# Decode's indexer, selection and attention issued between the matmuls of the features' projection

**Profile.** How to read it: one execution, slowest core, us unless ns; L and a number is a source line. 1 busy time by engine, 2 the same in 40 slices (tenths; PEclk the granted TensorE clock), 3 DMA queues, 4 the chain that set the end, 5 groups by cost and what they waited for, 6 DMA issues and landing times. The chain is left out here.

```text
span 3774.3 us, 40390 instructions
## 1 busy us (share of the span) xinstructions
PE 2888.9 (77%) x15241; PEld 1925.6 (51%) x15241; DVE 1912.5 (51%) x3251; ACT 1250.0 (33%) x2088; POOL 419.1 (11%) x518
## 2 busy tenths in 40 slices
PE   6979999999985777776681325778777777777778
PEld 3434444444435777776571314345555555555555
DVE  3320010013226555554127432788988787988942
ACT  0000000011112221221120000477677768577773
POOL 0000000000001142233000310111010000000010
PEclk9999999999997899999555755788888888898889
DMA  3112222111111021111310112765433332232223
GB/s 93 58 48 67 103 92 84 50 39 67 51 50 49 9 57 29 29 29 32 146 46 0 16 37 47 173 170 137 123 95 95 95 82 66 74 89 59 73 73 101
DMA packets 258431, 267.31 MB, mean 71 GB/s; under 512 B 41267, under 2 KB 200691, under 8 KB 252590
## 3 DMA queue, kind: packets, MB, share of 16 engines
q1 hardware_dynamic: 241830, 197.12, 19.7%
q0 software_dynamic: 7872, 60.89, 4.3%
q10 hardware_dynamic: 8544, 6.83, 0.6%
HBM read 200.80 MB, written 63.98 MB: 70 GB/s over the span
## 5 line engine op out<-in xcount | busy, mean ns | idle before, releaser
L368 PE MATMUL ps_f<-hT,w_blk 128*128 128x512 f32 x1792 | 778.2, 595 | 21.9 <-DMA w_blk<-in_w_in 21.9
L368 PEld LDWEIGHTS ps_f<-hT,w_blk 128*128 128x128 f32 x1792 | 338.8, 190 | 444.9 <-issue 422.0
L1427 PE MATMUL ps_a<-kidxT,qi_tile 128*128 128x512 f32 (+3 forms) x1216 | 347.9, 427 | 120.5 <-DVE row_max L1722 76.1
L1538 ACT ACTIVATE relu<-ps_a 128x1024 f32<-128x1024 f32 (+5 forms) x352 | 276.2, 811 | 403.0 <-PE ps_a L1427 274.4
L1645 DVE SCALAR_TENSOR_TENSOR score<-relu,val,score 128x1024 f32<-128x1024 f32 (+5 forms) x330 | 331.1, 1033 | 44.2 <-ACT relu L1538 35.9
L1427 PEld LDWEIGHTS ps_a<-kidxT,qi_tile 128*128 128x128 f32 x1216 | 247.1, 219 | 202.7 <-DVE row_max L1722 95.2
L1450 PE MATMUL ps_a<-ident,logit 128*128 128x128 f32 x1088 | 168.6, 301 | 123.9 <-ACT relu L1538 57.9
L1651 DVE TENSOR_SCALAR_CACHE_REDUCE hit_dve<-score,mids 128x384 bf16<-128x384 f32 (+6 forms) x182 | 255.2, 1402 | 0.3
L1547 ACT ACTIVATE hit_act<-score,mids 128x512 bf16<-128x512 f32 (+6 forms) x182 | 247.1, 1357 | 18.5 <-DVE half_delta L1696 17.5
L1441 PE MATMUL ps_a<-keyT,q_tile 128*128 128x512 f32 (+3 forms) x640 | 205.3, 451 | 60.9 <-ACT probT L1567 34.3
L1722 DVE CUSTOM_DVE_ANT_0 logit<-ps_a,mask_bias 128x1024 f32<-128x1024 f32 (+7 forms) x192 | 170.9, 910 | 143.8 <-PE ps_a L1441 136.8
(11 more groups left out here) (431 smaller groups left out, 4265.5 us busy)
## 6 DMA issues: line engine op xcount, KB each, us to landing
w_out_blk<-in_w_out SPq DMA_DIRECT2D x272, 128.0 KB, 2.8
w_out_blk<-in_w_out SPq DMA_DIRECT2D x136, 256.0 KB, 3.0
featT<-out_stage POOLq DMA_DIRECT2D x28, 1024.0 KB
qi_tile<-featT SPq DMA_DIRECT2D x56, 256.0 KB, 4.6
qi_tile<-feat_low SPq DMA_DIRECT2D x56, 256.0 KB, 5.6
w_blk<-in_w_in SPq DMA_DIRECT2D x24, 512.0 KB
feat_low<-low_stage POOLq DMA_DIRECT2D x12, 1024.0 KB, 8.4
qkv_in<-featT SPq DMA_DIRECT2D x16, 768.0 KB
```

The source lines that it names most:

```text
L368: last = pe.matmul(ps[:, n, :], w_blk[:, u, b, :], hT[:, b, n * 512:(n + 1) * 512], start=(b == 0), stop=(b == KB - 1))
L1427: last = pe.matmul(ps[:, c - c0:e - c0], qi[:, part, h, :], keep["kidxT"][:, c:e], start=part == 0, stop=part == 1)
L1538: act.activation(relu[k % 2][:, 0:c1 - c0], ps_a[place["i", t, h, n] % 3][:, 0:c1 - c0], ACT.Relu).then_inc(S["relu_done"], 1)
```

**Timings so far.**

- Time, median of 3: 3729.12 us (3727.09 to 3772.9)
- The profiled execution's own time: 3776.21 us
- Its span in the trace: 3774.3 us
- Mean granted TensorE clock: 0.86
- PE busy: 2888.9 us (77%)
- DVE busy: 1912.5 us (51%)
- ACT busy: 1250.0 us (33%)
- POOL busy: 419.1 us (11%)
- DMA: 267.31 MB, 71 GB/s

**Task.**

```python
h = _rmsnorm(x, norm_g)
q, k, v, z_a, qi, ki, wi, qkv, z_g, a_g, b_g = jnp.split(h @ w_in, splits, axis=-1)
...
qkv_c = silu(causal_conv(qkv, conv_w))            # 4 taps over time
...
# decode, for each of the 8 sequences
ki_past = cache_kidx[layer, page_table].reshape(Bd, P, IDX_DIM)        # 8192 keys of 64
s = jnp.einsum('...thd,...sd->...ths', qi, ki_all) * (IDX_DIM ** -0.5)
sc = jnp.einsum('...ths,...th->...ts', jax.nn.relu(s), wi) * (N_IDX_HEADS ** -0.5)
_, sel = lax.top_k(sc, 256)
k_sel, v_sel = cache_k[layer, phys, off], cache_v[layer, phys, off]
bias = rel_table[_rel_bucket(qpos[None, :, None] - sel)]
o = _sparse_attend(q, k_sel, v_sel, valid, bias)  # softmax over the 256, 8 heads
```

**Patch.**

`bias_tables`, `decode_tables`, `decode_indexer`, `decode_select` and `decode_attention` are gone as stages; `decode_delta` stays behind the delta rule. Their work is issued by one function with the projection of the features. TensorE counts slots, one behind every second matmul of the projection (16 in a block, 448 in all), and a table says what of decode is issued in which slot. VectorE does its part of decode once in every quarter of a block. The blocks go in the order qi, qkv, q, z_a. Index pages are gathered in quarters (1 MB each, two buffers). One-hot tiles are made in chunks of 26 columns instead of 129. Stores go from the sync engine's queue, behind the weight loads. The four taps of the convolution are spread over the quarters of the following block, and the SiLU comes in two halves a block later still. Decode's buffers share memory with each other, and the keys' transposed tiles are allocated after this stage.

```diff
-def project_features(nc, d, keep, hT, h_small):
+BLOCKS = list(range(4, 12)) + list(range(16, 28)) + list(range(4)) + list(range(12, 16))
+N_QI, CONV_END, SPLIT_END, N_POS = 8, 20, 24, 28
+CHUNKS = [(0, 26), (26, 52), (52, 78), (78, 104), (104, 129)]
+BIAS_AT, WI_AT, FLIP_AT = 16, 20, 48
+QI_AT, NEW_AT, GROUP_AT = 130, 133, 134
+GROUPS = 16 * PAIRS
+PEAK_AT, SPREAD_AT, ROUND_AT, SURE_AT = 204, 208, 216, 328
+RANK_AT, HOT_AT = (336, 344), 353
+FLAG_AT = HOT_AT + len(CHUNKS) * PAIRS
+Q_AT, DIAG_AT, SUM_AT, OUT_AT = 388, 390, 422, 430
+def features_and_decode(nc, d, keep, hT, h_small):
...
         @block.sync
+            def load_w(i):
+                if i >= 2:
+                    sp.wait_ge(s_ready, i - 1)
...
+            def store(i):
+                u, fb = i % 2, BLOCKS[i]
+                if is_split(i):
+                    sp.wait_ge(f_split, 4 * nth_split(i) + 4)
+                elif is_conv(i):
+                    sp.wait_ge(silu_done, 2 * (i - N_QI) + 2)
+                else:
+                    sp.wait_ge(f_copied, 4 * nth_copy(i) + 4)
+                sp.dma_start(d["featT"][fb * P:(fb + 1) * P, :], out[:, u, :]).then_inc(out_stored[u], 16)
+                if is_split(i):
+                    sp.dma_start(d["feat_low"][fb * P:(fb + 1) * P, :], low[:, u, :]).then_inc(low_stored[u], 16)
...
+            for i in range(2, N_POS):
+                load_w(i)
+                store(i - 2)
+                if i == 2:
+                    bias()
+                if i == 23:
+                    lists()
...
         @block.gpsimd
+            def gather_keys(r):
+                if r >= 2:
+                    pool.wait_ge(S["turned"], 4 * (r - 1))
+                n, k = r // QUARTERS, r % QUARTERS
+                pool.indirect_dma_start(kidx[r % 2], None, d["kidx_by_quarter"], bass.IndirectOffsetOnAxis(
+                    ap=quarter[:, n, k:k + 1].bitcast(U32), axis=0)).then_inc(k_loaded[r % 2], 16)
...
         @block.tensor
+            def turn_keys(m):
+                r = m // 4
+                pe.wait_ge(k_loaded[r % 2], 16 * (r // 2 + 1))
+                if m:
+                    pe.wait_ge(S["turn_copied"], m)
+                for i in range(4):
+                    c = (4 * (m % 4) + i) * P
+                    last = pe.transpose(ps_a[:, i * P:(i + 1) * P], kidx[r % 2][:, c:c + P], keep["ident"][:, :])
+                last.then_inc(S["turned"], 1)
...
+            def list_chunk(k):
+                n, c = k // len(CHUNKS), k % len(CHUNKS)
+                c0, c1 = CHUNKS[c]
+                pe.wait_ge(S["hot_ready"], k + 1)
...
+            def decode(at):
+                if GROUP_AT <= at <= GROUP_AT + GROUPS:
+                    m = at - GROUP_AT
+                    if m < GROUPS:
+                        turn_keys(m)
+                    if m:
+                        score_keys(m - 1)
...
+                if (ROUND_AT <= at < ROUND_AT + 4 * BISECT and at % 4 == 0) or at == SURE_AT:
+                    k = BISECT if at == SURE_AT else (at - ROUND_AT) // 4
+                    pe.wait_ge(S["counted"], k + 1)
+                    pe.matmul(ps_a[:, 0:PAIRS], same_half[:, :, :], bound[:, 1, :], start=True,
+                              stop=True).then_inc(S["summed"], 1)
...
+                if HOT_AT <= at < FLAG_AT:
+                    list_chunk(at - HOT_AT)
...
             for i in range(N_POS):
                 pe.wait_ge(fw_loaded[u], loads[u])
                 for n in range(4):
+                    if i and is_split(i - 1):
+                        pe.wait_ge(f_split, 4 * nth_split(i - 1) + n + 1)
+                    elif i:
+                        pe.wait_ge(f_copied, 4 * nth_copy(i - 1) + n + 1)
                     for b in range(KB):
+                        last = pe.matmul(ps[:, n, :], w_blk[:, u, b, :], hT[:, b, cols(n)], start=(b == 0),
+                                         stop=(b == KB - 1))
+                        if b == KB - 1:
+                            last.then_inc(f_ready, 1)
+                        if b % 2:
+                            decode(16 * i + 4 * n + b // 2)
...
         @block.scalar
+            for i in range(N_POS):
+                for n in range(4):
+                    at = 16 * i + 4 * n
+                    for x in range(3):
+                        copy_keys(at + x)
+                    evict(i, n)
+                    copy_keys(at + 3)
+                    if i >= 2 and is_conv(i - 2) and is_conv(i) and n in (1, 2):
+                        silu(i - 2, n - 1)
...
         @block.vector
+                for x in range(len(CHUNKS) * PAIRS):
+                    if at == (HOT_AT + x - 3) // 4:
+                        hot(x)
...
+            for i in range(N_POS):
                 for n in range(4):
+                    if n == 0 and i:
+                        small(i - 1)
+                    if i and is_conv(i - 1):
+                        conv_tap(i - 1, n)
+                    if is_split(i):
+                        split(i, n)
+                    decode(4 * i + n)
```

More of the change, by code:

```diff
@@ L320, in project_features @@
         ps = s.ps("ps_f", [P, 4, 512])
-        ps_s = [s.ps(f"ps_s{i}", [P, 512]) for i in range(2)]
+        ps_m = s.ps("ps_m", [P, 512])
+        ps_a = s.ps("ps_a", [P, 512])
+        ps_b = [s.ps(f"ps_b{i}", [P, 512]) for i in range(2)]
         fw_loaded = [s.sem(f"fw_loaded{u}") for u in range(2)]
@@ L355, in _, with score_keys @@
         @block.tensor
         def _(pe):
+            def turn_keys(m):
[7 more added lines that the diff above has]
+                last.then_inc(S["turned"], 1)
+            def score_keys(m):
+                pe.wait_ge(S["turn_copied"], m + 1)
+                ch, n = m // 4, m // 16
+                if m % 4 == 0 and ch >= 2:
+                    pe.wait_ge(S["weighted"], ch - 1)
+                if m == 0:
+                    pe.wait_ge(S["q_block_ready"], 3)
+                for i in range(4):
+                    c = (4 * (m % 4) + i) * 32
+                    for half in range(2):
+                        last = pe.matmul(ps_b[ch % 2][64 * half:64 * half + 64, c:c + 32],
+                                         kT[m % 2][:, i * P + 64 * half:i * P + 64 * half + 64],
+                                         q_blk[:, 2 * n + half, :, :], start=True, stop=True)
+                last.then_inc(S["scored"], 1)
@@ new lines, in bias_rows, with flip_rows @@
+            def bias_rows():
+                pe.wait_ge(S["bias_loaded"], 32)
+                pe.matmul(ps_a[0:HEADS, 0:3 * P], b_rel, b_hot, start=True, stop=True).then_inc(S["bias_made"], 1)
+                for c in range(3):
+                    last = pe.matmul(ps_b[0][:, c * HEADS:(c + 1) * HEADS], b_hot[:, c * P:(c + 1) * P], b_rel,
+                                     start=True, stop=True)
+                last.then_inc(S["bias_made"], 1)
+            def flip_rows(c):
+                if c == 0:
+                    pe.wait_ge(S["bias_read"], 16 * HEADS)
+                    pe.wait_ge(S["flip_made"], 1)
+                    pe.wait_ge(S["bias_copied"], 2)
+                if c >= 2:
+                    pe.wait_ge(S["near_ready"], c - 1)
+                pe.matmul(ps_b[c % 2][:, :], flip, rev[:, c * 512:(c + 1) * 512], start=True, stop=True).then_inc(
+                    S["flipped"], 1)
@@ new lines, in index_weights, with turn_query @@
+            def index_weights():
+                pe.wait_ge(S["tables_made"], 1)
+                pe.wait_ge(s_free, WI_AT // 16)
+                for n in range(PAIRS):
+                    last = pe.matmul(ps_m[:, 384 + n * IDX_HEADS:384 + (n + 1) * IDX_HEADS],
+                                     seq_of[:, 2 * n:2 * n + 2, :], keep["samp"][:, T_WI:T_WI + IDX_HEADS],
+                                     start=True, stop=True)
+                last.then_inc(S["w_ready"], 1)
+            def turn_query():
+                pe.wait_ge(s_free, N_QI)
+                for h in range(IDX_HEADS):
+                    for i in range(2):
+                        last = pe.matmul(ps_m[64 * i:64 * i + 64, 256 + h * NB:256 + (h + 1) * NB],
+                                         keep["small"][0:NB, F_QI + h * DH:F_QI + (h + 1) * DH],
+                                         keep["ident"][0:NB, 0:NB], start=True, stop=True)
+                last.then_inc(S["q_turned"], 1)
@@ new lines, in spread_new @@
+            def spread_new():
+                pe.wait_ge(S["new_ready"], 1)
+                pe.wait_ge(s_free, (NEW_AT + 12) // 16)
+                for n in range(PAIRS):
+                    last = pe.matmul(ps_m[:, 448 + n:449 + n], seq_of[:, 2 * n:2 * n + 2, :], new_s[:, :],
+                                     start=True, stop=True)
+                last.then_inc(S["new_spread"], 1)
+            def list_chunk(k):
+                n, c = k // len(CHUNKS), k % len(CHUNKS)
+                c0, c1 = CHUNKS[c]
+                pe.wait_ge(S["hot_ready"], k + 1)
```

(199 more changed lines are left out.)

1061 lines of the change are left out of this document (448 added, 613 removed).

**Outcome.** New time over old: 0.9294, so faster.

| | Before | After |
|---|---|---|
| Time, median | 3749.85 us of 4 (3727.09 to 3772.9) | 3493.48 us of 4 (3491.6 to 3497.22) |
| Ratio | | 0.9294, 95% interval 0.9239 to 0.9349 |
| Span in the trace | 3774.3 us | 3490.0 us |
| Mean granted TensorE clock | 0.860 | 0.906 |

The kernel is 7% faster. The kernel before comes out at two times on the same inputs: in the longest series of it, 13 executions beside the last experiment, nine took 3769 to 3778 us, three took 3724, 3734 and 3735 us, and one 3763 us. So its median moves with the mixture, and both traces are best compared with each other: 3774.3 and 3490.0 us, 284.3 us apart.

The account below looks back on a forecast made before the run. The features' projection was taken as a TensorE stage with nothing to spare, at full clock. Removing 453 us of serial stages, less 100, 20, 25 and 15 given back, takes 293 us from 3729: 3436 us, range 3375 to 3505.

Parts of the forecast that it names:

- The serial stretch goes, all 453 us of it.: From 1788 to 2241 us, TensorE busy 232 of 453 us at clock 0.55: removed, idle time and all.
- TensorE's work in it comes back as 100 us.: Transposes, scores, list matmuls and small products between projection matmuls: most should take half at clock 1.00, estimated 100 us.
- VectorE's work fits beside the blocks.: Hot tiles of 4.4 us each and bisection rounds fit beside projection blocks of some 30 us.
- The quarter pages: Index page gathers, 1 MB per 11 us, should arrive in time.
- Five list chunks wait some 4 us each, 20 us.: Behind a quarter block's last matmul, a list chunk waits for eviction, split and fresh hot tile: some 4 us, five times.
- Weight loads land 2 us late in twelve blocks, 25 us.: In conv blocks the next weight load stands behind a 1 MB store on the sync queue: perhaps 2 us late, twelve times.
- The lists' round trip and the tail, 15 us.: The lists' round trip and the tail were given 15 us together.
- The strongest way to the other side: In-order queues make every block wait, weights 10 us late in each of 28: about 3720 us; within 2% had 0.04.
- 293 us less than 3729: Whole kernel: 453 us less the costs given back, taken from 3729 us, giving about 3436 us.

Follow-up runs that it names:

- the last experiment: Kernel before, with two added 128x512 matmuls ahead of only the first 8 of the indexer's 64 key-transpose groups: 3737.12 us, 0.9934 of before.

**Why the prediction was right.**

The main cause of the gain is that 453 us of serial stages, in which TensorE was busy for only 232 us at a mean clock of 0.55, were turned into 183 us of growth of the features' stage. With those parts of decode left out of both kernels, they proved to cost 432 us as stages and 186 us woven in: 246 us of a gain of some 280. The rest, 34 us, was there without them: bias tables that are made between matmuls (18 us), some 14 us at the hand-over to the key transposes, because the last block has no convolution behind it any more, and an earlier start.

The prediction was 3436 us in a range of 3375 to 3505; the time is 3493, 57 us above the forecast and 12 us below the range's upper end. The mechanism was right in the main, and several sizes were not. Of the terms only two came out near their size, the stretch that goes and the five waits, and the sum agrees with the traces because the other errors cancel, which is luck. Point by point:

- **The serial stretch goes, all 453 us of it.** Right: 453.2 us between the same two landmarks. The reason given for the slow selection, bisection and gathers, was half right. TensorE waited 59.9 us for VectorE in the rounds and 24.5 us for the one-hot tiles, but the gathers began only at 2132 us, behind all of that.
- **TensorE's work in it comes back as 100 us.** This step was too low. It came back as about 150 us: 81 for the indexer, 39 for the list matmuls, 7 for the bisection, 7 for the bias tables, 16 for the attention. Even half of the 229 us that the step adds up (70, 68, 36 and 55) is 115 and not 100. Against half, the indexer took 81 instead of 69 and the small products 30 instead of 28, so the reason given, half the time because the clock is full, held roughly for both. A group of transposes and scores fell from 2.05 to about 1.2 us. When two matmuls of 512 columns were put ahead of each group in the old stage, the clock rose from 0.50 to 1.00 and the two kinds of matmuls cost 38.4 and 42.1 us, the same as woven in. The reason failed for the list matmuls, 39 instead of 18: they cost 36 us before and 40 after (4 of them slow clock behind the waits below). They were counted "at about half clock", by the mean of a long stretch, and in their own 43 us of it the clock was 0.92. A chunk of 26 of them takes 1.83 us at 1.00, and there are 20.
- **VectorE's work fits beside the blocks.** Right: 26 rounds of bisection grew seven blocks by 6.3 us together, with no wait of TensorE for VectorE. The quarter pages came in time too: TensorE waited for no gather.
- **Five list chunks wait some 4 us each, 20 us.** The waits were 21.6 us, five of 4.1 to 4.7, by the mechanism named: ScalarE evicts the quarter from PSUM, VectorE splits it, and only then makes the one-hot tile. What the step left out is that behind each wait the clock was 0.50 for a while: a chunk of 2.27 to 2.98 instead of 1.83 us, projection matmuls of 2.89 to 3.43 instead of 1.98, 9.3 us in all. With the one-hot tiles for that slot made ahead of the split, and nothing else moved, the two blocks with the lists lost 28.6 us, the clock stayed at 1.00 and the kernel took 3464 us. So 29 us of what was there to win were lost by the order of VectorE's instructions, not by VectorE's speed.
- **Weight loads land 2 us late in twelve blocks, 25 us.** Wrong: 0 us. The load went out 0.4 us behind the store of 1 MB, 7 to 12 us before the block's end in ten blocks, and was there in time in each. The 8.4 us that the step took for the store was of a row whose store of 1 MB goes out right behind another of 1 MB.
- **The lists' round trip and the tail, 15 us.** 1.8 us at one block; the tail gained 13 us instead.
- **The strongest way to the other side** (weights 10 us late in every block) did not come: one late load in 28.

The terms' errors nearly cancel. TensorE's work was 50 us too low and the lists' waits 11 us, the clock behind them included; the weights were 25 us too high, and round trip and tail 29 us, with 2.3 us of an earlier start counted to them. So 293 us were forecast and 284 us lie between the traces. The larger part of the 57 us of the miss is the base. The sum was read from a trace of 3774 us and taken from a median of 3729 us, of three runs of a kernel that takes about 3730 us in some executions and 3773 in most. That step, "293 us less than 3729", failed by 45 us; 9 us are the sum's, and 3.5 the time outside the span.

Where do the two times come from? With the added matmuls ahead of the first 8 of the indexer's 64 groups only, the clock rose, and the rest of the indexer held it at 1.00: ten executions took 3733 to 3742 us at mean clocks of 0.874 to 0.876, and none was at 3773. The kernel before at 3734 us has a mean clock of 0.871, and of 0.857 to 0.860 at 3769 to 3778 us. That its shorter executions are those in which the clock rose somewhere in the indexer fits both numbers, but no trace of one was taken, so it is inferred and not shown.

It also sets a bound on what weaving did for the clock. The indexer's loop loses 38 us that way, where it stood, for eight pairs of matmuls, and the kernel 34 us by the medians; of the 284 us, about so much could be had without weaving. In the traces the 221 us in which TensorE was idle in the old stretch went and its 232 busy us became 150, against 33 us of new waits and of slow clock behind them. So the larger part is idle time that is now covered: VectorE's bisection, the gathers, the round trips at the stages' ends.

**What to carry to other kernels.**

Work whose stage is idle or slow-clocked can be put between the matmuls of a dense stage at close to its own TensorE time; read that time from a stretch with the clock you will have, and per kind of matmul, since a kind that already ran near the full clock does not gain. In a woven schedule look for the slot that lies behind the last matmul of a unit: what another engine must make for it should stand ahead of that engine's own wait for the unit, which was worth 29 us here for a few lines. Take the sum and the base from the same execution, and look at the mean clocks of the runs before trusting a median of three.

**What the runs showed of the hardware.**

- TensorE was busy for 133 of 135 us in the old indexer, with transposes and scores, at a granted clock of 0.50 throughout. With two matmuls of 512 columns ahead of each group it was 1.00 (0.99 over the 194 us of the loop). With those ahead of the first eight groups only, it stayed at 1.00 for the remaining 56, for some 70 us. So one and the same stream of instructions ran at either level, by what stood ahead of it.
- A wait of 4.1 to 4.7 us in an otherwise full TensorE was followed within 1 us by matmuls at 0.50, each of five times; with waits of 0.5 to 0.7 us, a slot later, in the kernel with the tiles made ahead of the split, the clock stayed at 1.00.
- A store of 1 MB and, 0.4 us behind it on the same queue, a load of 512 KB left TensorE with no wait at a block's end 7 to 12 us later, in each of ten blocks.
